# mLSTM scores and state read from the convolved input; queries multiplied by w_q w_k^T

**Profiler page.** How to read it: one execution, slowest core, us unless ns; L and a number is a source line. 1 busy time by engine, 2 the same in 40 slices (tenths; PEclk the granted TensorE clock), 3 DMA queues, 4 the chain that set the end, 5 groups by cost and what they waited for, 6 DMA issues and landing times. The chain is left out here.

```text
span 1669.6 us, 34683 instructions; the slowest of 8 cores (1660.0 to 1669.6 us)
## 1 busy us (share of the span) xinstructions
PE 1382.8 (83%) x11364; PEld 777.5 (47%) x11364; DVE 849.1 (51%) x2353; ACT 984.4 (59%) x1592; POOL 184.3 (11%) x259
## 2 busy tenths in 40 slices
PE   1356858888849999989998999989995999729998
PEld 1233324545425555555565556655562444304443
DVE  2445948888844433364324533263313777605554
ACT  4774746666624677766775677756792666502222
POOL 2001003444440000100010000000001000010000
PEclk9998969999969999999999999999997999959999
DMA  9741000000041000200030000000002110075553
GB/s 215 211 139 11 1 1 1 2 2 2 2 38 15 2 2 2 27 2 2 2 27 2 2 2 2 2 2 2 2 2 26 14 14 1 1 151 190 203 205 147
DMA packets 46844, 69.66 MB, mean 42 GB/s; under 512 B 30160, under 2 KB 30288, under 8 KB 46672
## 3 DMA queue, kind: packets, MB, share of 16 engines
q1 hardware_dynamic: 14544, 52.34, 9.5%
q0 software_dynamic: 32128, 15.10, 8.1%
HBM read 65.75 MB, written 16.78 MB: 49 GB/s over the span
## 5 line engine op out<-in xcount | busy, mean ns | idle before, releaser
L989 ACT ACTIVATE pt<-psw 128x1024 bf16<-128x1024 f32 (+1 forms) x576 | 510.4, 964 | 178.7 <-PE psw L927 174.8
L944 PE MATMUL psw<-V,pt 128*128 128x129 bf16 x4224 | 343.7, 222 | 12.4 <-DVE osb L1042 6.2
L944 PEld LDWEIGHTS psw<-V,pt 128*128 128x128 bf16 x4224 | 242.2, 98 | 137.1 <-issue 132.0
L927 PE MATMUL psw<-qd,kd 64*128 64x512 bf16 (+3 forms) x1152 | 215.1, 368 | 6.2 <-ACT pt L989 2.8
L905 PE MATMUL psw<-hT,wd 128*128 128x512 bf16 x768 | 185.0, 386 | 15.2 <-POOL V L880 11.5
L366 PE MATMUL psw<-hT,wm_bf 128*128 128x512 bf16 x512 | 122.8, 385 | 12.4 <-ACT zs L559 9.5
L1160 PE MATMUL psw<-hT,wc 128*128 128x512 bf16 x512 | 123.9, 387 | 9.3 <-DMA wc<-w_in 8.5
L905 PEld LDWEIGHTS psw<-hT,wd 128*128 128x128 bf16 x768 | 71.8, 99 | 90.0 <-issue 22.9
L883 POOL TENSOR_TENSOR dsm<-dsm,dmhalf 128x4 f32<-128x4 f32 x32 | 32.3, 1008 | 734.6 <-DVE dsm L1069 734.6
L927 PEld LDWEIGHTS psw<-qd,kd 64*128 64x128 bf16 x1152 | 59.5, 93 | 98.0 <-issue 51.0
L182 PE MATMUL psw<-ident_bf,xn 128*128 128x128 bf16 x272 | 34.4, 306 | 82.3 <-ACT xn L137 82.3
(11 more groups left out here) (192 smaller groups left out, 2022.6 us busy)
## 6 DMA issues: line engine op xcount, KB each, us to landing
xt<-x SPq DMA_DIRECT2D x32, 512.0 KB, 4.8
hT<-x SPq DMA_DIRECT2D x32, 512.0 KB, 4.1
out<-hT SPq DMA_DIRECT2D x32, 512.0 KB, 2.9
wd<-w_in POOLq DMA_DIRECT2D x16, 256.0 KB, 10.5
wm_bf<-w_in POOLq DMA_DIRECT2D x8, 384.0 KB, 38.5
hT<-w_out POOLq DMA_DIRECT2D x12, 256.0 KB, 20.5
wkv_bf<-w_kv POOLq DMA_DIRECT2D x8, 256.0 KB, 16.2
wc<-w_in POOLq DMA_DIRECT2D x8, 256.0 KB, 8.5
```

The costliest lines, as they stand in the source:

```text
L927: x = pe.matmul(pair(s)[:, m, f:512], lhsT=kdb[h % 2][r, kb * 128:(kb + 1) * 128], rhs=qdb[(8 * h + g) % NQ][r, f:512], start=True, stop=T ...
L944: x = pe.matmul(ps[4 + a // 3][:, (a % 3) * 129:(a % 3 + 1) * 129], lhsT=ptb[s % NP][:, m, t * 128:(t + 1) * 128], rhs=V1b[h % 2][:, kb, : ...
L989: act.activation(out=ptb[s % NP][:, :, f:512], in_=pair(s)[:, :, f:512], func=AF.Exp).then_inc(d_exp, 1)
```

**Starting point.**

| | us |
|---|---|
| median of 3 runs | 1669.52 (1668.99 to 1671.1) |
| time of the profiled execution | 1671.18 |
| span in its profile, slowest core | 1669.6 (all cores 1660.0 to 1669.6) |
| TensorE busy | 1382.8 (83%) |
| ScalarE busy | 984.4 (59%) |
| VectorE busy | 849.1 (51%) |
| GpSimd busy | 184.3 (11%) |
| convolution and projection of blocks | about 141 to 221 in the trace |
| gate rows | about 222 to 240 |
| chunk loop | about 251 to 470 |

**Task.**

```python
x_cv = silu(causal_depthwise_conv(x_m, conv_w, conv_b))
xch, xmh = heads(x_cv), heads(x_m)          # (B, S, 4, 128)
q = einsum('bshd,hde->bshe', xch, wq_m)
k = einsum('bshd,hde->bshe', xch, wk_m)
v = einsum('bshd,hde->bshe', xmh, wv_m)
gates = concat([q, k, v]) @ w_if + b_if
h = mlstm_chunkwise(q, k, v, i_pre, f_pre)  # chunks of 128 tokens:
    s_qk = einsum('bhtk,bhsk->bhts', qb, kb) * exp(d - m_t)
    num  = s_qk @ vb + inter * (C @ qb);  den = sum(s_qk) + inter * (n . qb)
    h    = num / max(|den|, exp(-m_t))
    C_new = decay * C + einsum('bhs,bhsv,bhsk->bhvk', wa, vb, kb)
    n_new = decay * n + einsum('bhs,bhsk->bhk', wa, kb)
y_m = (head_layernorm(sigmoid(o_m) * h) + skip_m * x_cv) * silu(z_m)
# then differential attention, memory cross-attention, output projection, final RMSNorm
```

**Patch.** The projection kf and its evictions to kT go. Once, ahead of the blocks, w_q w_k^T is computed per head from the transposed weights into bank ps[7], and VectorE writes it over w_q in `wqkv`; TensorE's gate products wait for one more event of `m_mgc`. The scores read `xcv` itself in the place of kT. The projection k becomes a product with the identity, which turns xcv so that tokens are on partitions. `skip_x`, which scales xcv in place, also waits for the scores of its chunk. The rotation of the three banks has five uses in a chunk instead of six while c < 27.

```diff
--- before.py
+++ after.py
@@ -219,12 +219,12 @@
 
 
     order = [("xm", 4 * b + h) for b in range(NB) for h in range(4)]
-    order += [(n, h) for h in range(4) for n in ("q", "kf")]
-    order += [(n, 4) for n in ("q", "kf")]
+    order += [("q", h) for h in range(4)]
+    order += [("q", 4)]
     order += [(n, c) for c in range(2) for n in ("k", "v", "z", "o")]
     for c in range(NT):
         if c < NT - 5:
-            order += [(n, c + 5) for n in ("q", "kf")]
+            order += [("q", c + 5)]
         if c < NT - 2:
             order += [(n, c + 2) for n in ("k", "v", "z", "o")]
     use = {kind: u for u, kind in enumerate(order)}
@@ -313,6 +313,7 @@
             def skip_x(c):
 
                 pool.wait_ge(m_rot, use[("k", c)] + 1)
+                pool.wait_ge(l_s, c + 1)
                 pool.tensor_tensor(out=xcv[:, :, tok(c)], in0=xcv[:, :, tok(c)],
                                    in1=part[:, SK:SK + 4].unsqueeze(2).to_broadcast([128, 4, 128]), op=ALU.mult).then_inc(l_xs, 1)
 
@@ -373,9 +374,6 @@
                 o = take(("q", 4 * b + h))
                 pe.matmul(o[:], lhsT=wqkv[:, 0, h, :], rhs=xcv[:, h, cols], start=True, stop=True,
                           skip_group_check=True).then_inc(m_rot, 1)
-                o = take(("kf", 4 * b + h))
-                pe.matmul(o[:], lhsT=wqkv[:, 1, h, :], rhs=xcv[:, h, cols], start=True, stop=True,
-                          skip_group_check=True).then_inc(m_rot, 1)
 
             def front_gate(c):
 
@@ -393,21 +391,20 @@
                     o = take((n, c))
                     for h in range(4):
                         src = xcv[:, h, tok(c)] if j == 1 else xmy[:, h, xcol(c * 128, 128)]
-                        m = pe.matmul(o[:, h * 128:(h + 1) * 128], lhsT=src, rhs=wqkv[:, j, h, :], start=True, stop=True,
-                                      skip_group_check=True)
+                        m = pe.matmul(o[:, h * 128:(h + 1) * 128], lhsT=src, rhs=ident_bf[:] if j == 1 else wqkv[:, j, h, :],
+                                      start=True, stop=True, skip_group_check=True)
                     m.then_inc(m_rot, 1)
 
             def scores(c):
                 if c % 4 == 0:
                     for h in range(4):
                         ready(("q", c + h))
-                        ready(("kf", c + h))
                 if c >= 1:
                     pe.wait_ge(l_mask, c)
                 if c >= 3:
                     pe.wait_ge(l_bk, c - 2)
                 for h in range(4):
-                    m = pe.matmul(ps[3][:, h * 128:(h + 1) * 128], lhsT=kTb[(c // 4) % 2][:, h, tin(c)],
+                    m = pe.matmul(ps[3][:, h * 128:(h + 1) * 128], lhsT=xcv[:, h, tok(c)],
                                   rhs=qTb[(c // 4) % 2][:, h, tin(c)], start=True, stop=True, skip_group_check=True)
                 m.then_inc(l_s, 1)
 
@@ -466,13 +463,18 @@
                               skip_group_check=True)
             m.then_inc(m_mg, 1)
 
+            for h in range(4):
+                m = pe.matmul(ps[7][:, h * 128:(h + 1) * 128], lhsT=wT[:, h, :], rhs=wT[:, 4 + h, :], start=h == 0, stop=True,
+                              skip_group_check=True)
+            m.then_inc(m_mg, 1)
+
             def gates(b):
                 ready(("xm", 4 * b + 3))
                 ready(("xm", 4 * b + 2))
                 ready(("xm", 4 * b + 1))
                 pe.wait_ge(m_xcv, 4 * b + 4)
                 if b == 0:
-                    pe.wait_ge(m_mgc, 2)
+                    pe.wait_ge(m_mgc, 3)
                 else:
                     pe.wait_ge(m_gtok, b)
                 for tt in range(4):
@@ -568,7 +570,6 @@
                     act.wait_ge(l_ab, 4 * (b - 2) + 4)
                     act.wait_ge(l_s, 4 * (b - 2) + 4)
                 evac(("q", 4 * b + h), qTb[p][:, h, :])
-                evac(("kf", 4 * b + h), kTb[p][:, h, :])
 
             def front_keys(c):
                 if c >= 2:
@@ -635,6 +636,8 @@
             dve.wait_ge(m_mg, 1)
             dve.tensor_copy(out=mg[:, 0, :, :], in_=ps[5][:, 0:32].rearrange("p (h g) -> p h g", g=8)).then_inc(m_mgc, 1)
             dve.tensor_copy(out=mg[:, 1, :, :], in_=ps[6][:, 0:32].rearrange("p (h g) -> p h g", g=8)).then_inc(m_mgc, 1)
+            dve.wait_ge(m_mg, 2)
+            dve.tensor_copy(out=wqkv[:, 0, :, :], in_=ps[7][:].rearrange("p (h d) -> p h d", d=128)).then_inc(m_mgc, 1)
 
             def gate_rows(b):
                 dve.wait_ge(m_gate, b + 1)
```

**Outcome.** Change in run time: -0.62%.

The changed kernel takes 1659.46 us (median of 6 runs) where the kernel before takes 1669.16 (median of 6): a ratio of 0.9938, 95% interval 0.9926 to 0.9951, which is 10.3 us less (8.2 to 12.4). One of the six runs of the changed kernel was slow, at 1802.02 us with a lower granted clock on one die; it is in that median and not in the ratio, and the other five have their median at 1658.33. The forecast was 1662.9 us, with 1660.0 to 1666.6 as its range: the direction was right, the gain larger, and the time lies just outside the range.

What follows compares the result with a forecast made beforehand. It took a loop tying TensorE and VectorE, neither full, to bound the chunk. 1669.5 - 4.3 (loop) - 2.0 (gate rows) - 0.3 (before first chunks) = 1662.9 us; range 1660.0 to 1666.6, 8 times in 10.

Steps and rivals of the forecast that it cites:

- The step of its mechanism that failed: Chunk loop: TensorE and VectorE tied in a loop, neither full; 7.04 us a chunk with q and kf.
- The chunk falls to 6.88 us and no lower: Chunk loop: without kf, 27 chunks fall from 7.04 us to the 6.88 us of late chunks, set by VectorE's mask.
- TensorE's idle 0.40 us ahead of v: Chunk loop: TensorE idles 0.40 us until ScalarE has evicted q from the bank that v takes.
- the term for the loop: Chunk loop: 27 x (7.04 - 6.88) = 4.3 us saved.
- Four evictions fewer ahead of the exponentials, 2.0 us: Gate rows: ScalarE evicts four projections instead of eight while VectorE waits, 4 x 0.49 = 2.0 us saved.
- 0.3 us for the fifth ahead of the first chunks: Just ahead of the first chunks: one more kf goes, estimated at 0.3 us saved.
- The short wait for q's bank moves to z and fits into the slack: Chunk loop: z takes q's bank, and its short wait fits into the slack ahead of the mask.
- The rival: Chunk loop: late q eviction delays z and the projections; 0.2 us lost in 27 chunks, about 1672.6 us; slower had 0.04.
- The product of the weights is free: Before the first projection: well under 1 us on VectorE while it waits anyway, so no cost.
- The new wait of `skip_x` costs nothing: Chunk loop: skip_x's added wait is over before GpSimd gets there, so no cost.

**Why the prediction was right in direction and too small.**

The measured gain is 10.3 us (8.2 to 12.4), and its main cause is ScalarE's eviction of the dropped key projection, not the projection itself. With that eviction alone put back into the changed kernel (ScalarE copies q's bank twice) the mLSTM stage took 349.4 us, against 341.2 changed and 349.6 before; with the matmul alone put back it took 343.3, and its loop of chunks 212.4 against 212.3. Of the 8.2 us that came out of that stage 4.5 are the loop's. They are the eviction's alone. The other 3.7 lie ahead of the loop and behind it, and there the eviction alone brings 3.3 back and the matmul alone 2.1.

The sum forecast 6.6 us less. It missed 3.7 of the 10.3: 0.2 in the loop, 0.5 ahead of the first chunks, 0.7 behind the loop, where it had no term, and about 2 in stages whose code is unchanged, where it had none either; about 0.4 are left between traces and times. The step of its mechanism that failed is what held a chunk before the change: it tied TensorE and VectorE in one loop and named no other, and it was a ring through ScalarE.

Two rings run through a chunk, each a chain of steps that starts again from its own end. The first goes through VectorE: attend, outputs, state update, mask, then TensorE's turned output (the transpose of the normalised hs), o projection and attend. It is 6.88 us long: in the changed kernel, from the attend at 385.05 us to the outputs (386.07), the two steps of the state update (387.03 and 387.81), the mask (388.81), the turned output (389.74), o (390.20) and the next attend (391.93), 1.02 + 0.96 + 0.78 + 1.00 + 0.93 + 0.46 + 1.73 = 6.88. (Whether the outputs wait there for attend or for ScalarE's tanh of o, which ends 0.08 us ahead of their first instruction, the trace leaves open; both follow the o projection.) The second goes through ScalarE: attend, the q matmul, the evictions of q, the dropped projection and k, the four normalisations, then the same turned output, o and attend. These are its lines in the timeline of the kernel before, between the attend at 384.79 us and the one at 391.83: q's matmul, three evictions, the normalisations, the turned output, and o.

```profile
385.71 0.38 PE L374 MATMUL psw<-xcv,wqkv 128*128 128x512 bf16 x1
...
386.19 0.60 ACT L542 ACTIVATE wm_bf<-psw 128x512 bf16<-128x512 f32 x1 [0.53 <-PE psw L374]
...
386.68 0.59 ACT L542 ACTIVATE kT<-psw 128x512 bf16<-128x512 f32 x1
...
387.15 0.60 ACT L542 ACTIVATE kt<-psw 128x512 bf16<-128x512 f32 x1
...
387.63 1.65 ACT L609 ACTIVATE hs<-hs,sm 128x128 f32<-128x128 f32 x4
...
389.64 0.63 PE L449 MATMUL psw<-cstt,hs 128*128 128x128 f32 x4 [0.34 <-ACT hs L609]
...
390.10 1.89 PE L366 MATMUL psw<-wm_bf,hT 128*128 128x512 bf16 x8
```

From start to start, from one attend to the next, that is 0.92 + 0.48 + 0.49 + 0.47 + 0.48 + 2.01 + 0.46 + 1.73 = 7.04 us, and the chunk took just that. One eviction less makes it 6.55; the first ring, 6.88, then ends last. Both lengths were seen: with VectorE's mask put ahead of its state update the changed kernel's chunk fell to 6.55 us and the loop from 212.3 to 202.3, while the same move on the kernel before left the chunks that have the projection at 7.03 and more, and took 1.3 us out of the loop.

Point by point:

- *The chunk falls to 6.88 us and no lower, because the ring through the mask is left: right.* Nearly all of the changed kernel's chunks took 6.88 us, and the turned output waited for the mask in 19 chunks of 19 between 300 and 430 us. The loop lost 4.5 us where 4.3 were forecast. With the matmul alone put back this wait shrank from 12.8 to 8.8 us in 19 chunks and the loop stayed.
- *What held the chunk before: named wrongly.* The prediction spoke of TensorE and VectorE, and of TensorE's idle 0.40 us ahead of v. Its two lengths were those of late chunks and early chunks, and it never said what made the early ones longer. The waits of the kernel before had it: 14 of 18 waits of the turned output ended with ScalarE's normalised hs. The wait of 0.40 us that it named was no limit, as TensorE idled again behind it. That the term for the loop came out right is luck: the second ring, at 6.55, happened to fall below the first, and the late chunks that the forecast went by had no q either, so they couldn't show that.
- *Four evictions fewer ahead of the exponentials, 2.0 us: right in size,* 1.95 measured. But it took the matmuls too: with these alone put back 1.5 us of it was lost, because TensorE, with a granted clock of 0.50 there, then needs 0.85 us for the two projections that stand ahead of each eviction.
- *0.3 us for the fifth ahead of the first chunks: too small,* 0.8 measured. The first z projection began 0.48 us earlier after the logarithm (10.07 us against 10.55, median of the cores). The rest is TensorE's clock, and in part chance. It rose from 1.2 to 2.4 GHz while that projection ran: on core 4 the granted clock was 0.50 of full speed from 238 to 239 us and 0.98 from 239 to 240 in the changed kernel, 0.50 from 242 to 243 and 0.95 from 243 to 244 before. From z's start to o's it was 2.49 us where it had been 2.87. From core to core of the changed kernel this time runs from 2.23 to 3.37 us, and with the mask put first, which changes nothing here, its median was 2.77 against 2.50. The lines of the changed kernel:

```profile
237.46 2.65 PE L367 MATMUL psw<-hT,wm_bf 128*128 128x512 bf16 x8
...
239.95 1.89 PE L367 MATMUL psw<-wm_bf,hT 128*128 128x512 bf16 x8
```

- *No term for the stretch behind the loop: 0.7 us measured.* The last interval between outputs, which counts to the loop, grew from 5.55 to 5.93 us on core 4, so about 0.3 us of the 0.7 are a gain. What it comes from was not tried.
- *No term for the other stages: about 2 us measured, unexplained.* The unchanged stages took 1173.9 us against 1176.4 and 1175.2 in two traces of before. In five other variants, also in those whose mLSTM stage took as long as before, they took 1171.3 to 1174.2, and one of these is the kernel before with nothing but VectorE's mask moved (1173.2). The differential stage alone spreads over 6 us from core to core. Whether the 2 us belong to the program or to the runs stays open; they are what put the time outside the range, which stopped at 1660.0.
- *The short wait for q's bank moves to z and fits into the slack: right.* z waits 0.39 us in the changed kernel, and its loop is bound by the mask all the same. The rival, that ScalarE comes so late to q's eviction that the chain of projections loses 0.2 us a chunk, did not come true. Even with one more eviction ahead of it, when z waited 0.88 us and the chunk was at 7.03, the turned output waited once more behind it, for hs in 13 of 19 chunks.
- *The product of the weights is free: right.* The blocks took 81.4 us against 81.3, and VectorE idled 5.36 us between that copy (0.69 us) and its first convolution.
- *The new wait of `skip_x` costs nothing: right.* GpSimd's product began 1.00 us behind attend (386.05 us) where it had begun 0.98 behind it (385.77).

The engine that set the chunk was the least busy of the three. Between 300 and 430 us of the kernel before, on core 4 (columns: window, length, then busy time and count of TensorE, its weight load, VectorE, ScalarE, GpSimd, the granted clock, DMA share and GB/s):

```profile
300.00:430.00 130.00, 113.43 (x854) 65.09 (x851) 112.94 (x383) 86.69 (x184) 64.67 (x94) 1.00 0.01 2
```

ScalarE was busy for 86.69 of 130 us, TensorE for 113.43, VectorE for 112.94. The Trainium skill, Perfetto Trace Analysis, section "Identifying the Most-Contended Engine", says to find the engine with the highest occupancy, TensorE judged by its FLOPs and its weight loads and not by its busy time, and to optimise that one first. By the row above that is VectorE, as TensorE's weight loads were busy for 65.09 us. Here the measurement differs: the kernel before lost 1.3 us of its loop when the state update came out of VectorE's ring, and 0.49 us of ScalarE's time in a chunk was worth the whole 4.5 us of the loop. Taking 0.22 us of TensorE's time out of each chunk was worth nothing. The Trainium skill, on the same page, section "Optimization Strategy", says to take the gaps on the engine of interest and find which semaphore ends them and what raises it; by that rule the waits of TensorE between 300 and 430 us, 19 for q's eviction and 14 for hs, point at ScalarE, and the trace agrees.

**What to carry to other kernels.**

Where two engines are each 87% busy and neither is full, write down every ring through the stage with its length, and take from the longest; a saving is worth no more than the distance to the next one, here 0.15 us of an eviction's 0.49. The list of what ends the last wait of one engine in a chunk (here 14 to 4) names the ring before anything is built; a longer wait that is followed by another on the same engine, as the 0.40 us ahead of v, does not, and a releaser that changes after an edit says that the limit has moved. When a ring is left that consists of an order of instructions, as with the mask behind the state update, reordering it can be worth more than the work removed: here 10 us of the loop against 4.5.

**What the runs showed of the hardware.**

VectorE's multiplication of the state by the decay took 1.07 us in nearly every chunk of the changed kernel, and 0.70 us in all chunks once the mask stood ahead of it. First the changed kernel, then the same with the mask first; the columns are the line's count, then its shortest, median and longest duration in ns, and its first and last start.

```profile
L728 DVE TENSOR_TENSOR Cn<-Cn,Ebc x31: 696/1073/1078, 249.9 to 456.6; 128x516 f32<-128x516 f32 x31
```

```profile
L728 DVE TENSOR_TENSOR Cn<-Cn,Ebc x31: 696/696/699, 253.0 to 450.1; 128x516 f32<-128x516 f32 x31
```

In the changed kernel GpSimd's product of hs and zs begins ahead of it and runs into it; in the other it has ended. VectorE lost up to 0.38 us a chunk so, inside the ring that sets the loop, and GpSimd lost nothing: its product took 1.16 us in both kernels. The lines of the changed kernel:

```profile
387.18 1.16 POOL L339 TENSOR_TENSOR xmy<-hs,zs 128x512 bf16<-128x512 f32 x1
...
387.81 1.07 DVE L728 TENSOR_TENSOR Cn<-Cn,Ebc 128x516 f32<-128x516 f32 x1
```

The overlap, from VectorE's start to GpSimd's end, is 0.53 us here, and VectorE's multiplication is longer than 0.70 by 0.37. In a late chunk of the kernel before (GpSimd from 429.05 us for 1.15, VectorE from 430.00 for 0.76) they are 0.20 and 0.06. That holds throughout: over all cores of the changed kernel and the one before there are 413 multiplications that began while GpSimd's product ran, with overlaps of 0.15 to 0.53 us, and each took 0.70 us plus the overlap less 0.14 to 0.15. The 83 that began outside it, and all 248 of the kernel with the mask first, took 0.70. So VectorE's multiplication ended some 0.55 us behind GpSimd's product however early it had begun. The Trainium skill, SBUF — State Buffer, section "Summary: rules for kernel authors", says that when a VectorE instruction has two SBUF inputs and the GpSimd one reads SBUF, the second of the two to issue blocks until the first has finished; the trace agrees, but for the 0.14 us.
